# Pool products in other bank pairs, gates scaled one by one, and norm roots taken from PSUM: a change to a two-block network kernel on one core

## The diff under test

The four pool products move from gemm_ps to the pairs s_ps, t_ps, o_ps and again s_ps, and their places in the order become: products 0 and 1, glu round 0, product 2, glu round 1, product 3, the other glu rounds; weights are loaded and split in that order. The gates are scaled one tile at a time, four behind each pi round and behind that round's pool tiles, and the silu of a gate follows one round later. The low parts of g are made in one piece of eight before the last two pool splits. In every norm ScalarE reads the ones product from PSUM and applies scale, eps and root in one instruction. In the post norms and the final one, the squares of the last two tiles are made by ScalarE and enter the ones product as two further matmuls.

```diff
+def wp_unit(r):
+    return (0, 1, 4, 7)[r]
+def glu_unit(r, j):
+    return (2 + 3 * r if r < 2 else 4 + 2 * r) + j
...
+        last_sqs = [rstd[:], sq[:, 1]]
...
             def root(norm):                                   # ScalarE
-                act.wait_ge(var_done, NORMS[norm] + 1)
-                to = rstd_lat if norm[0] == "c" else rstd[:]
-                act.activation(to, to, ACT.Sqrt).then_inc(sqrt_done, 1)
+                i, to = NORMS[norm], rstd_lat if norm[0] == "c" else rstd[:]
+                act.wait_ge(eps_set, 1)
+                act.activation(C("warm", i), C("eps"), ACT.Sqrt)
+                act.wait_ge(ssq_out, i + 1)
+                act.activation(to, o_ps[:, 0, :], ACT.Sqrt, bias=C("eps"),
+                               scale=1.0 / (512 if norm[0] == "c" else D)).then_inc(sqrt_done, 1)
...
                 through(("wo", l), 32)
+                for f in range(2):
+                    act.wait_ge(mm_done, unit_end(("wo", l), 31) + f + 1)
+                    if f:
+                        act.wait_ge(ssq_in, SSQ[f"post{l}"])
+                    act.activation(last_sqs[f], gemm_ps[:, f, :], ACT.Square).then_inc(last_sq, 1)
                 root(f"post{l}")
...
+            for f in range(2):
+                act.wait_ge(fin_in, f + 1)
+                act.wait_ge(ssq_in, SSQ["fin"])
+                act.activation((rstd, sin_t)[f][:], tiles[:, 14 + f], ACT.Square).then_inc(last_sq, 1)
             root("fin")
...
-            def rms(norm, n_feat):                            # VectorE
+            def rms(norm):
                 to = rstd_lat if norm[0] == "c" else rstd[:]
-                dve.wait_ge(ssq_out, SSQ[norm])
-                ts(to, o_ps[:, 0, :], 1.0 / n_feat, EPS, ALU.mult, ALU.add).then_inc(var_done, 1)
                 dve.wait_ge(sqrt_done, NORMS[norm] + 1)
                 dve.reciprocal(to, to).then_inc(rstd_done, 1)
...
+            def scale_gate(nth):
+                n = GATE_TURN[nth]
+                v = gates_s[:, n] if n < 8 else gates_p[:, n - 8]
+                tt(v, v, rstd[:], ALU.mult).then_inc(gates_scaled, 1)
+
             for r in range(4):
                 pool_round(r)
                 if r == 0:
-                    dve.wait_ge(gates_back, 16)
-                    for v in (gates_s, gates_p):
-                        tt(v, v, rstd[:].unsqueeze(1).broadcast_to([P, 8, T]), ALU.mult).then_inc(gates_scaled, 1)
+                    dve.wait_ge(gate_out, 16 * (SPILLED * LAYERS + 8))
                 for f in range(2):
                     dve.wait_ge(bank_taken[f], at[("pi", 0)][1] + r + 2)
                     pool_tile(GROUPS[r] * 2 + f, 2 * r + f)
-                    if r < 3:
-                        silu_gate(4 * r + 2 * f)
-                        silu_gate(4 * r + 2 * f + 1)
+                    if r:
+                        silu_gate(4 * r - 4 + 2 * f)
+                        silu_gate(4 * r - 3 + 2 * f)
+                if r == 0:
+                    dve.wait_ge(gates_back, 16)
+                for nth in range(4 * r, 4 * r + 4):
+                    scale_gate(nth)
                 if r < 2:
                     pool_split_lo(r)
-            dve.wait_ge(g_ready, 12)
-            for h in range(2):
-                wp_out(h)
-                pool_split_lo(2 + h)
-                silu_gate(12 + 2 * h)
-                silu_gate(13 + 2 * h)
-                for k in range(4 * h, 4 * h + 4):
-                    dve.wait_ge(hi_done, VERS["g"] + k + 1)
-                    stt(act_lo[:, k], tiles[:, 8 + k], 0.5, act_hi[:, k].bitcast(F32), ALU.mult,
-                        ALU.subtract).then_inc(act_ready, 1)
-            dve.wait_ge(g_ready, 16)
-            wp_out(2)
-            wp_out(3)
...
+            for k in range(8):
+                dve.wait_ge(hi_done, VERS["g"] + k + 1)
+                stt(act_lo[:, k], tiles[:, 8 + k], 0.5, act_hi[:, k].bitcast(F32), ALU.mult,
+                    ALU.subtract).then_inc(act_ready, 1)
+            pool_split_lo(2)
+            pool_split_lo(3)
+            wp_out(0)
+            wp_out(1)
...
+            wp_product(0)                                     # TensorE
+            wp_product(1)
+            glu_round(0)
+            wp_product(2)
+            glu_round(1)
+            wp_product(3)
+            for r in range(2, 8):
+                glu_round(r)
...
-            ones_product("fin", cos_t[:])
+            ones_product("fin", [cos_t[:], rstd[:], sin_t[:]], 2 * LAYERS)
```

More of the change, by code:

```diff
@@ L133, in plan_units @@
     add(("pi", 0), 16, 4)
-    add(("wp", 0), 4, 4)
-    add(("glu", 0), 16, 8)
+    add(("glu", 0), 20, 8)
     add(("wo2", 0), 40, 8)
@@ L223, in build_program @@
         wide = att[:, 0:8192].rearrange("p (k n) -> p k n", k=KT)
+        last_sqs = [rstd[:], sq[:, 1]]
         c_at, n = {}, 0
-        for name, w in PARAM_LAYOUT + [("prod", 4), ("lam", 2), ("elam", 4), ("rcol", 4), ("half_pi", 1), ("magic", 2), ("gelu_1", 1), ("neg_sink", 32)]:
+        for name, w in PARAM_LAYOUT + [("prod", 4), ("lam", 2), ("elam", 4), ("rcol", 4), ("half_pi", 1), ("magic", 2), ("eps", 1), ("warm", 10), ("gelu_1", 1), ("neg_sink", 32)]:
             c_at[name] = (n, w)
@@ L303, in build_program @@
         sq_done = sem("sq_done")
-        ssq_in, ssq_out, var_done, sqrt_done, rstd_done = (sem(k) for k in (
-            "ssq_in", "ssq_out", "var_done", "sqrt_done", "rstd_done"))
+        ssq_in, ssq_out, sqrt_done, rstd_done = (sem(k) for k in ("ssq_in", "ssq_out", "sqrt_done", "rstd_done"))
+        eps_set, last_sq = sem("eps_set"), sem("last_sq")
         rcol_tp, rcol_done = sem("rcol_tp"), sem("rcol_done")
@@ L331, in build_program @@
         p_in, pt_tp, pt_hi, pt_ready = sem("p_in"), sem("pt_tp"), sem("pt_hi"), sem("pt_ready")
-        glu_tanh, pleg_tanh = sem("glu_tanh"), sem("pleg_tanh")
-        fin_scaled, fin_out = sem("fin_scaled"), sem("fin_out")
+        wp_taken, pleg_tanh = sem("wp_taken"), sem("pleg_tanh")
+        fin_in, fin_scaled, fin_out = sem("fin_in"), sem("fin_scaled"), sem("fin_out")
         NORMS = {}
@@ L471, in _, with wp_load, glu_load @@
             wide_cols(("pi", 0), w2, GROUPS[3] * UC, 1, after=3)
[L472 to L475, removed]
             wg = w_glu_2[0].rearrange("(k p) f -> p k f", p=P)
             u0 = at[("glu", 0)][0]
-            with sp.Fori(0, 4) as i:
-                for h in range(2):
[L480 to L484, removed]
+            def wp_load(r):
+                u = u0 + wp_unit(r)
+                slot_free(u)
+                load(None, u % RING, w_raw[:, u % RING, 0:2], w_pool_2[0, GROUPS[r]].rearrange("(k p) f -> p k f", p=P))
+            def glu_load(r):
+                for j in range(2):
+                    u = u0 + glu_unit(r, j)
+                    slot_free(u)
+                    for half in range(2):
+                        c = r * 128 + 1024 - half * 1024
+                        load(None, u % RING, w_raw[:, u % RING, :, half * 128:half * 128 + 128],
+                             wg[:, j * UK:(j + 1) * UK, c:c + 128], 16)
+            wp_load(0)
+            wp_load(1)
+            glu_load(0)
+            wp_load(2)
+            glu_load(1)
+            wp_load(3)
+            for r in range(2, 8):
+                glu_load(r)
             wo2 = w_out_2[0].rearrange("(k p) f -> p k f", p=P)
@@ L846, in gate_tanh_step @@
             def gate_tanh_step(nth):
-                act.wait_ge(gates_scaled, 2)
+                act.wait_ge(gates_scaled, nth + 1)
                 if nth >= 2:
@@ L857, in pool_split_hi @@
                     if r >= 2:
-                        act.wait_ge(mm_done, unit_end(("wp", 0), r - 1))
+                        act.wait_ge(mm_done, unit_end(("glu", 0), wp_unit(r - 2) + 1))
                     act.copy(sub_hi[:, 2 * (r % 2) + k], tiles[:, 2 * GROUPS[r] + k]).then_inc(pool_hi, 1)
@@ L862, in _ @@
                 through(("pi", 0), 4 * r + 4)
-                for h in range(2 if r < 3 else 0):
-                    for n in (4 * r + 2 * h, 4 * r + 2 * h + 1):
-                        gate_tanh_step(n)
+                for h in range(2 if r else 0):
+                    gate_tanh_step(4 * r - 4 + 2 * h)
+                    gate_tanh_step(4 * r - 3 + 2 * h)
                     through(("pi", 0), min(16, 4 * r + 5 + h))
@@ L868, in _ @@
                     pool_split_hi(r)
[L869 to L873, removed]
-                for k in range(4 * h, 4 * h + 4):
-                    act.wait_ge(mm_done, unit_end(("pi", 0), 16))
-                    act.activation(act_hi[:, k], tiles[:, 8 + k], ACT.Copy, scale=0.5).then_inc(hi_done, 1)
-            through(("wp", 0), 4)
+            act.wait_ge(mm_done, unit_end(("pi", 0), 16))
+            for k in range(8):
+                act.activation(act_hi[:, k], tiles[:, 8 + k], ACT.Copy, scale=0.5).then_inc(hi_done, 1)
+            through(("glu", 0), 1)
+            pool_split_hi(2)
+            through(("glu", 0), 2)
+            pool_split_hi(3)
```

(140 more changed lines are left out.)

## What the kernel has to compute

```python
def rms_norm(x, w, eps):            # before and behind each layer, and at the very end
    return x * lax.rsqrt(jnp.mean(x * x, axis=-1, keepdims=True) + eps) * w

# each attention layer
out = y @ w_out
x = x + rms_norm(out, post_w)       # the "post" norm

# second block, hn = rmsnorm(x, norm_gain)
proj = hn @ w_in                    # pool_in, pool_gate, ssm_in, ssm_gate, 1024 columns each
# pool_mixer: in 4 groups of 256 features, trailing mean over 2, 4, 8 or 16 tokens minus the token
mixed = einsum('blgc,gcd->blgd', pooled, w_pool)            # one 256x256 product per group
ya = mixed * pool_scale * silu(pool_gate)
# ssm_mixer: a diagonal state space, then a gelu g, and
hg = g @ w_glu
yb = hg[..., :1024] * sigmoid(hg[..., 1024:]) * silu(ssm_gate)
h = x + concatenate([ya, yb]) @ w_out
h = h + (p @ w_ple) * sigmoid(h @ w_ple_gate)
return rmsnorm(h, final_gain)       # the "fin" norm
```

## Baseline

| what | before |
|---|---|
| time, median of 3 (lowest to highest) | 2809.21 us (2805.49 to 2809.58) |
| time of the profiled execution | 2807.17 us |
| its span | 2805.4 us |
| TensorE matmul busy | 2661.4 us (95%) |
| VectorE busy | 1453.0 us (52%) |
| ScalarE busy | 934.7 us (33%) |
| GpSimd busy | 1195.4 us (43%) |
| mean granted TensorE clock | 0.98 |

### Its profile

The page is one execution under the profiler, slowest core; times in us unless marked ns, Lnnn a source line. Parts: engine busy times, 40 slices in busy tenths (PEclk is TensorE's granted clock), DMA queues, the critical chain, the costliest instruction groups (busy, mean ns, idle before and its releaser), DMA issues. The chain is left out here.

```text
span 2805.4 us, 34954 instructions
## 1 busy us (share of the span) xinstructions
PE 2661.4 (95%) x12638; PEld 2113.4 (75%) x12638; DVE 1453.0 (52%) x1969; ACT 934.7 (33%) x1882; POOL 1195.4 (43%) x860
## 2 busy tenths in 40 slices
PE   6999999999998899999999999899999889999996
PEld 5777887777787688787787778677666668788885
DVE  4554126549632845304646853585899783211524
ACT  4233214325422422311422642233455333322321
POOL 4453443442344444244244244354334444455542
PEclk9999999999999999999999999999999989999998
DMA  4332332231433333232232143252222323433331
GB/s 156 102 105 76 90 91 68 76 90 46 160 95 97 105 108 111 61 101 87 61 90 76 46 166 100 72 173 83 76 76 76 135 75 90 150 94 98 103 95 75
DMA packets 246198, 268.67 MB, mean 96 GB/s; under 512 B 20544, under 2 KB 237248, under 8 KB 243648
## 3 DMA queue, kind: packets, MB, share of 16 engines
q1 hardware_dynamic: 240512, 222.33, 26.7%
q10 hardware_dynamic: 5568, 44.74, 4.1%
HBM read 246.06 MB, written 20.97 MB: 95 GB/s over the span
## 5 line engine op out<-in xcount | busy, mean ns | idle before, releaser
L522 POOL TENSOR_TENSOR w_lo<-w_raw,w_hi 128x512 fp32r<-128x512 f32 x856 | 1195.2, 1420 | 1566.2 <-ACT w_hi L535 1566.0
L1693 PE MATMUL gemm_ps<-act_hi,w_hi 128*128 128x512 f32 x2816 | 1125.2, 400 | 65.2 <-DVE act_lo L956 25.3
L1694 PE MATMUL gemm_ps<-act_lo,w_hi 128*128 128x512 f32 x2816 | 1101.3, 391 | 0.0
L1695 PE MATMUL gemm_ps<-act_hi,w_lo 128*128 128x512 f32 x2816 | 1101.2, 391 | 0.0
L535 ACT CAST w_hi<-w_raw 128x512 fp32r<-128x512 f32 x856 | 486.6, 618 | 1373.6 <-PE gemm_ps L1695 1176.8
L1693 PEld LDWEIGHTS gemm_ps<-act_hi,w_hi 128*128 128x128 f32 x2816 | 531.6, 189 | 210.9 <-issue 84.9
L1695 PEld LDWEIGHTS gemm_ps<-act_hi,w_lo 128*128 128x128 f32 x2816 | 531.4, 189 | 113.4
L1694 PEld LDWEIGHTS gemm_ps<-act_lo,w_hi 128*128 128x128 f32 x2816 | 532.1, 189 | 110.1 <-issue 4.3
L948 DVE TENSOR_TENSOR tiles<-gemm_ps,rstd 128x512 f32<-128x512 f32 (+1 forms) x56 | 37.9, 689 | 263.1 <-PE gemm_ps L1695 259.8
L1357 DVE COPY tiles<-gemm_ps 128x512 f32 x32 | 22.2, 692 | 210.0 <-PE gemm_ps L1695 209.6
L1644 DVE TENSOR_TENSOR tiles<-gemm_ps,att 128x512 f32<-128x512 f32 x16 | 11.0, 690 | 141.6 <-PE gemm_ps L1695 141.6
(11 more groups left out here) (382 smaller groups left out, 3095.1 us busy)
## 6 DMA issues: line engine op xcount, KB each, us to landing
w_raw<-in_w_in_dram SPq DMA_DIRECT2D x248, 512.0 KB
w_raw<-in_w_out_dram SPq DMA_DIRECT2D x96, 512.0 KB
w_raw<-in_w_ple_gate_dram SPq DMA_DIRECT2D x32, 512.0 KB
gate_scratch<-att ACTq DMA_DIRECT2D x16, 512.0 KB, 2.6
x_scratch<-tiles ACTq DMA_DIRECT2D x4, 2048.0 KB, 8.2
att<-x_scratch ACTq DMA_DIRECT2D x2, 4096.0 KB, 12.5
w_raw<-in_w_glu_dram SPq DMA_DIRECT2D x32, 256.0 KB
tiles<-in_x_dram ACTq DMA_DIRECT2D x4, 1024.0 KB, 10.7
```

Of the source, the lines that this page charges most:

```text
L522: ins = pool.tensor_tensor(w_lo[:, s, k], w_raw[:, s, k], w_hi[:, s, k].bitcast(F32), ALU.subtract)
L1693: pe.matmul(ps, left_hi, right_hi, start=first, stop=False, skip_group_check=True)
L1694: pe.matmul(ps, left_hi, right_lo, start=False, stop=False, skip_group_check=True)
L1695: return pe.matmul(ps, left_lo, right_hi, start=False, stop=last, skip_group_check=True)
```

## Measured

The kernel now needs 0.87% less time.

The kernel after takes 2784.32 us (median of 4, 2781.95 to 2788.42) where the kernel before takes 2809.39 us beside it. The ratio is 0.9913 with a 95% interval of 0.9901 to 0.9926, so about 25 us were gained where 21 were forecast; the time lies inside the forecast range of 2781 to 2798 us. The profiled execution's span fell from 2805.4 to 2783.3 us.

A forecast was written before the change was run, and what follows sets the result against it. The prediction took TensorE to bound the kernel, 95% of the span, so only its gaps counted. Second pool round 10, tail 5 and norms 6 us sum to 21 us, giving 2788 us, range 2781 to 2798 us.

The forecast's parts named there:

- The second pool round: Pool stage: 7.3 us wait for the late-taken bank and 2.6 us of slow matmuls go, about 10 us gained.
- the third round's bank: Pool stage: rounds three and four carry the added scalings, about 0.65 us each, without stalling.
- The tail: Last pool matmul to first glu product: 30 us become 25 to 26, counting work paid later; about 5 us gained.
- four act_lo: VectorE's work between the last pool matmul and the first glu product: at most 4.6 us for these.
- The norms: Post norms and final norm, VectorE work moved to ScalarE: about 1.7 us twice and 1.9 us gained.
- the small norms: The other norms: with them the gain of the post and final norms comes to about 6 us.
- What would have made the kernel slower: VectorE takes every gemm bank late: two stalls of 10 us more, less the norms' 6 us, about 2823 us; slower 0.03.

## Looking back

### Why the prediction was right, and where its steps were off

**The main cause of the gain** is the pool stage, 17 us of 25: with that half of the change alone the kernel took 2790.1 instead of 2807.85 us, and the stage, from VectorE's first take of a pool round to the first product behind glu, fell from 221.0 to 203.9 us. Two things do it, and by the traces they bring more together than the two alone: 17.2 us of the stage against 9.8 and 3.5 us. With the products in banks of their own and glu begun after two of them, TensorE no longer waits for VectorE to empty a bank between the products: this alone, beside the new norms, brought the stage to 211.2 us in the one run that was traced, the slowest of four. With the silus a round later as well, and the scaling still in one piece ahead of the tiles, it was 204.0 us. The gates' part without the moved products gave only 217.6 us, since the work taken out of the second round's way came back in the tail, where the waits between the products grew from 13.9 to 18.2 us.

**The second pool round.** The forecast was that TensorE's 7.3 us wait for this round's bank and 2.6 us of slow matmuls behind it would go, because the first round's tiles come ahead of the scaling and the scaling is cut up. They went, and VectorE was idle for 4.16 us before it took the bank, where the forecast had it free about 4 us early. The 2.6 us were right in sum, though not as about 13 matmuls: in the kernel before, one took 0.80 us behind that wait and ten were paced 0.43 us. A new wait of 1.2 us for the third round's bank, which the forecast had ruled out, took part of the gain back: four scalings had been put at 2.6 us a round and took 4.61 us ahead of that bank. The reason given was only partly right, as two runs that keep the moved products show. With the scaling in one piece ahead of the tiles, as before, but the silus a round later, the wait was 2.6 us, and the bank had been taken in time; TensorE lacked weights, which ScalarE casts in order behind the pool tile. With the scaling in one piece behind the tiles there was no wait. So the order and the later silus clear the round; the cutting does not, and leaves 2.5 us of scaling in the tail. The sixteen single scalings of the kernel after took 3.59, 4.68, 4.71 and 2.49 us for four, 15.5 us in all; in one piece behind the tiles they took 9.86 us.

**The tail.** Forecast: 30 us from the last pool matmul to the first glu product become 17 to 18 us (its terms add up to 18.4), and with two products and 2.6 us for the clock to be paid later, 5 us are gained. Measured: the last pool matmul ends at 2275.6 us, the first glu product starts at 2289.6 us, 14.0 us. With 5.4 us for two products and 2.4 us for the slow matmuls (one of 0.80 us and nine paced 0.43 us instead of 0.23 us), that is about 22 us instead of 30, 8 to 9 us gained. The term that was mis-sized is VectorE's work: 4.6 us had been allowed for four act_lo, which took 2.42 us, and tiles and silus together took about 7.6 us (2277.0 to 2284.6 us) instead of 9.7 us.

**VectorE and GpSimd.** Why such terms are hard to size is in the traces. Before, act_lo took 2.49 us for four in one place, where GpSimd was idle, and 4.62 us in another, where it made the low parts of two weights beside them (2.94 us); with only the products moved eight took 9.1 us, while GpSimd worked through its weights beside them. After, VectorE ran eight in 4.89 us, and it was one of GpSimd's subtractions, 1.43 us on average over the program, that took 8.37 us:

```profile
2287.12 8.37 POOL L546 TENSOR_TENSOR w_lo<-w_raw,w_hi 128x512 fp32r<-128x512 f32 x1 [7.56 <-ACT w_hi L559]
```

In the first post norm of the kernel before, VectorE's square and sum of 1.67 and 1.63 us (from 903.32 and 905.03 us) ran beside two such subtractions, where those of the final norm, with no weights left to split, took 0.69 us each:

```profile
903.18 2.93 POOL L522 TENSOR_TENSOR w_lo<-w_raw,w_hi 128x512 fp32r<-128x512 f32 x2 [2.90 <-ACT w_hi L535]
```

Spans of GpSimd are rough in such records, and no run took the one engine away to prove the cause. The Trainium skill, "SBUF — State Buffer", section "Who interferes with whom", states that a VectorE instruction with two SBUF inputs contends with a GpSimd instruction that reads SBUF; act_lo is of that kind, and these durations agree with it.

**The norms.** Forecast: 1.7 us at each post norm, 1.9 us at the end, about 6 us with the small norms. From the last product to the reciprocal the post norms fell from 7.6 and 7.9 us to 4.5 us and the final one from 7.3 to 4.9 us: 3.1, 3.4 and 2.4 us, together 9 us. The mis-sized term is the square and the sum on VectorE, which took 1.67 and 1.63 us in the first post norm and not the 0.69 us that each took in the final norm, whose rows the forecast drew on. The mechanism held at the post norms, where the table load of 1.28 us stayed hidden beside the ones product. In the final norm it did not quite: the load and a one-column instruction behind it ended at 2764.36 us, about 0.3 us after the ones product. What the small norms gave, no run separates. With the norms alone the kernel took 2800.91 instead of 2807.85 us, a ratio of 0.9967 (0.9953 to 0.9982), which is 5 to 13 us.

**The sum.** 17 us from the stage and 9 us from the norms make 26; the median moved by 25 us, the two profiled spans by 22. In these two traces the first take of a pool round comes only 2.3 us earlier (2208.65 and 2206.31 us), although the two post norms had gained 6.5 us: 1.7 us were lost before the first of them, and the rest behind them. So the stage's 17 us are whole in the span, and of the norms' 9 us about 5 are. The 21 us of the forecast were low at the tail, by 3 to 4 us, and in the length of the three norms; that the norms' share of the whole time is above the 6 us forecast is not shown. What would have made the kernel slower, TensorE held up by a late bank in each pool round, did not come: one bank held it up, by 1.2 us.

### What to carry to other kernels

When an engine off the bottleneck holds a deadline (here VectorE, which must empty a bank), list its work in order with durations and move out of the way what is not due yet; but see where it lands, since moved work only gains if the bottleneck has something else to do there, such as products in banks of their own. Check the in-order engines for the same deadline: an operand that ScalarE makes ahead of the next weights can starve TensorE as a full bank can (2.6 us here). Splitting a long instruction has a price to measure: here the parts took 15.5 us and one piece in the same place 9.86 us, and the stage was 3.5 us shorter with the one piece.

### What the runs showed of the hardware that was not expected

The same short wait of TensorE is not always followed by the lower clock. In the second layer's first products TensorE waited 1.92 us before and 1.93 us after, each time behind twelve matmuls at full pace, and 4.4 us from there read (us, busy time and count of PE, PEld, DVE, ACT and POOL, granted clock, DMA share, GB/s), first before, then after:

```profile
956.20:960.60 4.40, 4.30 (x19) 3.58 (x20) 4.33 (x7) 1.81 (x4) 0.00 (x0) 1.00 0.09 19
```

```profile
954.90:959.30 4.40, 4.34 (x12) 3.41 (x13) 4.33 (x7) 1.77 (x4) 0.00 (x0) 0.63 0.07 15
```

With the full clock 19 matmuls began in the stretch, with a granted clock of 0.63, most of it at the lower level of 1.2 GHz, only 12. That is 7 matmuls or 1.6 us, more than half of what the first post norm had gained. With the norms alone the reciprocal of the second layer's first latent norm was 2.5 us early, and in the kernel after not at all; there the first post norm's reciprocal had been 1.35 us early, for the last matmul ahead of it had come 1.7 us later than before. So a gain of 1 to 3 us is better read from a stretch of the trace that ends before such a wait than from the whole time: the pool stage came out as 203.8 and 203.9 us in two kernels that share it, and as 221.0 and 221.3 us in the two that share the old one.
